# Weight sums of a Strassen product made by adding transfers

## The diff under test

VectorE no longer makes the sums. For each of the 24 pairs, ScalarE multiplies the pair in the stage buffer by -1 in place, and GpSimd then issues a transfer of 512 KB that reads the other block from HBM again and adds it into the stage buffer. Readers wait for that transfer. The sums are at other places in the list of steps, the pairs of the third product are split one half later, and the fourth lot of a round is released by the last `w_lo` that reads it and no longer by a sum.

```diff
@@ make_lots
-            freed[first + 3] = ("sum", sum_no[pair + 13])
+            freed[first + 3] = pair + 12
@@ make_steps
-        at_half = f if early else max(f, min(f + 1, need - 2))
+        at_half = f if early else max(f, min(f + (2 if in_products(n) and c == 2 else 1), need - 2))
@@
-            for where, q in ((("split_weights", p + 1), 1), (("half", HALF_AT[(n - 1, 2, 0)]), 4),
-                             (("split_weights", p + 11), 6)):
-                i = steps.index(where) + 1
+            for where, q in (((n - 1, 1, 0), 1), ((n - 1, 2, 0), 4), ((n - 1, 3, 1), 2), ((n, 0, 2), 6)):
+                i = steps.index(("half", HALF_AT[where])) + 1
                 steps[i:i] = [("weight_sum", p + 2 * q), ("weight_sum", p + 2 * q + 1)]
-            i = steps.index(("split_weights", p + 4))
-            steps[i:i] = [("weight_sum", p + 4), ("weight_sum", p + 5)]
@@
+        s_neg = sem("s_neg")
+        s_wsum = {(chain, e): sem(f"s_wsum{chain}{e}") for chain in range(2) for e in range(2)}
+        def sum_done(eng, pair):
+            _, e, q = LOT_OF[pair]
+            chain, r = int(q == 4), order(unit_of(2 * pair))
+            eng.wait_ge(s_wsum[chain, e], 16 * (r + 1 if chain else 3 * r + (1, 2, 6).index(q) + 1))
@@ GpSimd
+            def add_weights(pair):
+                lot, e, q = LOT_OF[pair]
+                n, h, half, _ = LOTS[lot - PRODUCT[q][1] + SUMMED[q][0]]
+                row0 = UNITS[n][2]
+                rows = w_mlp_out[row0:row0 + DM, HALF_W * half:HALF_W * (half + 1)]\
+                    .rearrange("(u two p) n -> two p u n", two=2, p=P)[h][:, 2 * e:2 * e + 2, :]
+                pool.wait_ge(s_neg, SUM_NO[pair])
+                pool.dma_start(stage_pair(pair), rows, accum_op=ALU.add).then_inc(s_wsum[int(q == 4), e], 16)
+            for pair in sorted(SUM_NO, key=SUM_NO.get):
+                add_weights(pair)
@@ ScalarE, high_weights
-                    act.wait_ge(s_wsum, SUM_NO[pair])
+                    sum_done(act, pair)
@@ ScalarE
+            def negate(pair):
+                lot, e, q = LOT_OF[pair]
+                if q == 4:
+                    lot_landed(act, SUMMED[q][1] + lot - PRODUCT[q][1])
+                else:
+                    act.wait_ge(s_low, pair - (8 if q == 6 else 2) + 1)
+                copy(stage_pair(pair), stage_pair(pair), scale=-1.0).then_inc(s_neg, 1)
@@ VectorE
-            def weight_sum(pair):
-                ...
-                dst = stage[LOTS[lot][3]][:, rows, :]
-                dve.tensor_tensor(dst, stage[LOTS[plus][3]][:, rows, :], stage[LOTS[minus][3]][:, rows, :],
-                                  ALU.subtract).then_inc(s_wsum, 1)
```

More of the change, by code:

```diff
@@ L182, in make_lots @@
                     sum_no[pair + 2 * q + e] = sums
-            freed[first] = ("low", pair + 14)
-            freed[first + 1] = ("low", pair + 10)
-            freed[first + 2] = ("low", pair + 8)
-            freed[first + 3] = ("sum", sum_no[pair + 13])
+            freed[first] = pair + 14
+            freed[first + 1] = pair + 10
+            freed[first + 2] = pair + 8
+            freed[first + 3] = pair + 12
             buf = a
@@ L192, in make_lots @@
                     of_pair[pair + 2 * c + e] = (len(lots), e, None)
-                freed[len(lots)] = ("low", pair + 2 * c + 2)
+                freed[len(lots)] = pair + 2 * c + 2
                 lots.append((n, c, None, buf))
@@ L510, in trunk @@
         s_low = sem("s_low")
-        s_wsum = sem("s_wsum")
+        s_neg = sem("s_neg")
+        s_wsum = {(chain, e): sem(f"s_wsum{chain}{e}") for chain in range(2) for e in range(2)}
         s_fold, s_combined = sem("s_fold"), sem("s_combined")
@@ L640, in _ @@
                 if buf in held:
-                    what, count = FREED[held[buf]]
-                    sp.wait_ge(s_low if what == "low" else s_wsum, count)
+                    sp.wait_ge(s_low, FREED[held[buf]])
                 held[buf] = lot
@@ L869, in _ @@
                     high_weights(n)
+                elif step == "weight_sum":
+                    negate(n)
                 elif step == "take":
@@ L1187, in _ @@
                     low_weights(n)
-                elif step == "weight_sum":
-                    weight_sum(n)
                 elif step == "fold":
```

## The program it belongs to

```python
h = h + cross_attention(hn, memn, w_xq[l], w_xkv[l], w_xo[l])
hn = rms_norm(h, norm_mlp[l])
a = jax.nn.relu(hn @ w_mlp_in[l])          # (512 x 1024) @ (1024 x 4096)
h = h + (a * a) @ w_mlp_out[l]             # (512 x 4096) @ (4096 x 1024)
return rms_norm(h, norm_final)
```

## Baseline

| what | before |
|---|---|
| median of 3 executions | 950.48 us (950.32 to 951.91) |
| profiled execution: time, span | 950.41 us, 948.7 us |
| TensorE busy, mean granted clock | 934.5 us (99%), 0.998 |
| VectorE busy | 552.2 us (58%) |
| ScalarE busy | 409.2 us (43%) |
| GpSimd busy | 14.4 us (2%) |
| HBM read | 89.76 MB |
| VectorE weight sums (L1022) | 24 of 1218 ns, from 641.6 to 841.2 us |

### Its profile

One profiled execution on the slowest core, in us unless ns is written; L12 is line 12 of the kernel. 1 busy time (PEld: TensorE's weight loads), 2 busy tenths in 40 slices (PEclk: granted clock), 3 DMA queues, 4 the chain that ended last, 5 costly groups with the idle time before them and its releaser, 6 DMA issues.

```text
span 948.7 us, 11934 instructions
## 1 busy us (share of the span) xinstructions
PE 934.5 (99%) x4677; PEld 762.6 (80%) x4677; DVE 552.2 (58%) x981; ACT 409.2 (43%) x678; POOL 14.4 (2%) x38
## 2 busy tenths in 40 slices
PE   7999999999999999999999999999999999999997
PEld 6878777777777878889988678998888888888886
DVE  6632676342546763778333534668847866885544
ACT  4431556344423333344434533366446445634522
POOL 4000000000000000000000000000000000000000
PEclk9999999999999999999999999999999999999999
DMA  9311221122111272343521242120531261062202
GB/s 289 123 40 64 90 89 45 46 89 89 46 44 45 89 264 80 121 135 100 189 89 45 92 174 86 48 90 0 175 137 45 89 223 45 0 218 93 89 1 88
DMA packets 44815, 92.62 MB, mean 98 GB/s; under 512 B 1772, under 2 KB 1864, under 8 KB 44760
## 3 DMA queue, kind: packets, MB, share of 16 engines
q1 hardware_dynamic: 43192, 86.54, 27.0%
q0 software_dynamic: 1568, 5.32, 1.8%
HBM read 89.76 MB, written 2.10 MB: 97 GB/s over the span
## 4 chain that ended last, share of the span: by engine, by line
PE 93%; DVE 3%; ACT 2%; DMA 1%; issue 0%; SPq 0%; ACTq 0%; DVEq 0%
PE bank L1391 69%; PE bank L1422 12%; PE bank L1595 1%; PE bank L1546 1%; PE bank L1489 1%; PE bank L1516 1%; PE bank L1501 1%; PE bank L1435 1%; DVE w_lo L1006 1%; PE bank L1533 1%; PE bank L1573 1%; PE bank L1560 1%; DMA stage<-in_w_in 1%; ACT w_hi L747 1%; PE bank L1534 0%
## 5 line engine op out<-in xcount | busy, mean ns | idle before, releaser
L1006 DVE TENSOR_TENSOR w_lo<-stage,w_hi 128x1024 fp32r<-128x1024 f32 x174 | 205.1, 1221 | 88.2 <-ACT w_hi L747 88.0
L1391 PE MATMUL bank<-act_hi,w_hi 128*128 128x512 f32 (+1 forms) x640 | 247.7, 387 | 0.1
L1391 PE MATMUL bank<-act_hi,w_lo 128*128 128x512 f32 (+1 forms) x640 | 242.7, 379 | 0.0
L1391 PE MATMUL bank<-act_lo,w_hi 128*128 128x512 f32 (+1 forms) x640 | 242.4, 379 | 0.0
L747 ACT ACTIVATE w_hi<-stage 128x1024 fp32r<-128x1024 f32 x174 | 174.3, 1051 | 98.3 <-PE bank L1391 36.5
L1391 PEld LDWEIGHTS bank<-act_hi,w_lo 128*128 128x128 f32 x640 | 120.3, 188 | 23.1
L1391 PEld LDWEIGHTS bank<-act_hi,w_hi 128*128 128x128 f32 x640 | 120.6, 188 | 21.8 <-DVE w_lo L1006 0.6
L1391 PEld LDWEIGHTS bank<-act_lo,w_hi 128*128 128x128 f32 x640 | 120.6, 188 | 21.4
L1391 PE MATMUL bank<-w_hi,act_hi 128*128 128x512 f32 (+1 forms) x264 | 103.0, 390 | 4.1 <-DVE act_lo L1213 2.7
L1391 PE MATMUL bank<-w_hi,act_lo 128*128 128x512 f32 (+1 forms) x264 | 101.2, 383 | 0.0
L1391 PE MATMUL bank<-w_lo,act_hi 128*128 128x512 f32 (+1 forms) x264 | 101.1, 383 | 0.0
(11 more groups left out here) (265 smaller groups left out, 1264.1 us busy)
## 6 DMA issues: line engine op xcount, KB each, us to landing
stage<-in_w_in SPq DMA_DIRECT2D x20, 1024.0 KB, 5.0
stage<-in_w_mlp_in SPq DMA_DIRECT2D x16, 1024.0 KB, 5.2
stage<-in_w_mlp_out SPq DMA_DIRECT2D x16, 1024.0 KB, 5.4
stage<-in_w_xkv SPq DMA_DIRECT2D x8, 1024.0 KB, 4.9
stage<-in_w_mix_out SPq DMA_DIRECT2D x4, 1024.0 KB, 5.0
stage<-in_w_xq SPq DMA_DIRECT2D x4, 1024.0 KB, 5.1
stage<-in_w_xo SPq DMA_DIRECT2D x4, 1024.0 KB, 5.0
x_tok<-in_x SPq DMA_DIRECT2D x4, 512.0 KB, 9.8
```

The costliest lines, as they stand in the source:

```text
L1006: dve.tensor_tensor(w_lo[:, r:r + 2, :], stage_pair(pair), w_hi[:, r:r + 2, :].bitcast(F32), ALU.subtract).then_inc(s_low, 1)
L1391: ins = pe.matmul(dst, still[q], moving[q], start=(k == 0 and q == 0), stop=(k == nk - 1 and q == 2))
```

## Measured

The edit hardly moved the run time (+0.42%).

| what | before | after |
|---|---|---|
| median | 950.54 us (950.32 to 951.91, 4 runs) | 955.69 us (954.27 to 956.68, 4 runs) |
| profiled execution: time, span | 950.41 us, 948.7 us | 954.27 us, 952.5 us |
| VectorE busy | 552.2 us | 525.2 us |
| ScalarE busy | 409.2 us | 431.2 us |
| GpSimd busy | 14.4 us | 43.3 us |

The ratio is 1.0042, with a 95% interval from 1.0029 to 1.0055: slower, by 0.42% or 4.0 us. VectorE gave up 27 us and ScalarE took 22 us, as the diff says. Neither bounds the kernel.

What follows compares the result with a forecast made beforehand. The prediction took TensorE to bound the kernel where the change acts: 0 gained and 0 to 1 us lost in each of three rounds, likeliest about 0.3 in all, gave 950.8 us, with a range of 949.9 to 958.0.

Steps and rivals of the forecast that it cites:

- VectorE's 29 us: 24 sums of 1.22 us leave VectorE, about 29 us; no matmul there waits for VectorE, so gain on the path 0.
- The negations are off the path: 24 negations added on ScalarE, about 1.0 us each, off the path.
- held back by 2.1 us without harm: ScalarE's take at 653.42 slips 2.1 us; `ff_lo` comes at 660.1, not 658.0; second product's last slab needs it at 660.9.
- The tight spot: Third product, three times: matmuls start at 664.3 us; its adding transfers just fit or miss by some tenths.
- the limit of about 7.6: Third product's two transfers must land about 7.6 us after each issue, by 661.9 and 663.2 us.
- the forecast limit for its landing: Third product's second transfer must land by 663.2 us, as VectorE needs 1.2 us after ScalarE's 1.0 us.
- the forecast of a miss by some tenths: At the third product, the adding transfers just fit or come some tenths of a us late.
- The estimate that an addition costs like two reads: An adding transfer reads two operands, so landing takes 6 to 8 us; a plain 512 KB by GpSimd takes 5.2.
- The sum, 0 to 1 us lost in each round and 0.3 in all: Whole kernel: 0 gained, 0 to 1 us lost in each of three rounds, likeliest 0.3 in all: 950.8 us.
- The strongest way to the other side: Adding transfers land in about 10 us, TensorE waits 2.4 us per round, 957.7 us; slower by over 0.2% had chance 0.40.
- the forecast of no change: Whole kernel: 950.8 us, no measurable change; chance 0.56 for within 0.2%.

## Afterwards

### Why the prediction held its range and missed the cause

**The main cause.** In each of three rounds the sum for the seventh product, the last of the round, is made by two transfers that GpSimd issues 1.0 us before SyncE issues the load of the round's fourth lot (a lot is one megabyte of weights). Both share the DMA engines. A packet of an adding transfer, about 2 KB, holds an engine for 181 ns, one of a plain load for 93 ns, so this load lands 10.3 to 11.6 us after its issue instead of 5.7 to 6.6. TensorE needs it for the sixth product and waits 0.32, 0.89 and 1.59 us in the three rounds. With only the last sum given back to VectorE, the other 18 pairs still made by transfers, the kernel measured 0.9998 of before; with the last sum's transfers copying and not adding, 0.9996.

The load had room for some 4 us of delay, and a second part of the change used up the end of that room. The third product's sum, which also arrives by transfer and whose splits stand one half later, holds ScalarE back, so that the last sum's transfers are issued 0.9 to 1.1 us later and the load 0.3 to 0.5 us later, counted from the start of the round's first product. With the last sum alone by transfer the loss was 0.10% (interval -0.02 to 0.22%), with all but the third product's sum by transfer 0.19% (0.07 to 0.31%), and with just the third and the seventh product's sums by transfer 0.53% (0.38 to 0.68%), at least as much as the full change with its 0.42%. The sum and the place of the splits were not changed apart, so which of the two makes the shift is not shown.

**TensorE bounds this part, and VectorE's 29 us are off its path.** Right. VectorE's busy time fell by 27 us, and the time did not fall.

**The negations are off the path, and ScalarE's first step on the last `mlp_in` result (`ff`) is held back by 2.1 us without harm.** Right in the changed kernel's trace: that step began at 655.37 instead of 653.42 us, the `ff_lo` made from it was done at 659.93 where 660.1 was forecast and 660.9 was the limit, and TensorE had no gap there. The room was small: where a second negation began about 0.9 us later, in the first round of the run that held the last sum's transfers back, TensorE lost 0.15 us.

**The tight spot is the third product, with an adding transfer landing in 6 to 8 us.** The size was right, and the place was tight, but it was not the place of the loss. The first transfer of each pair landed in 5.7 to 6.0 us and the second in 7.1 to 7.4, against the limit of about 7.6. The weights of the second were ready for their split at 663.20 us, which is the forecast limit for its landing, 663.2 us, to the last digit, and TensorE lost less than 0.1 us in all three rounds. With the third and the seventh product's sums alone by transfer it lost 0.1, 0.3 and 0.2 us here: the forecast of a miss by some tenths, beside 3.4 us of gaps ahead of the sixth product. The estimate that an addition costs like two reads fits what the queues show, 181 to 93 ns for a packet, a ratio of 1.94. The Trainium skill says in "Collectives: The Full Stack", section "The bandwidth ceiling: the fold count and why AG ≠ RS ≠ AR", that a collective whose steps add is slower than one whose steps copy because "the add needs **two source reads**", and gives a measured ratio of 1.93 between their rates; the ratio of the packet times here agrees with it, and no row here shows the reads themselves.

**The sum, 0 to 1 us lost in each round and 0.3 in all.** This step failed: the loss was 4.0 us by the ratio, 5.2 by the medians and 3.8 in the profiled executions. It priced each new transfer by whether its own data came in time, and put at nothing what it does to a load that runs beside it. The load of the fourth lot stood in the trace before: it was issued when the `w_lo` of the fourth product were done, 14.3 us after the first product, and the negations for the last sum could not come before the `w_lo` of the third product. That put both in the same microseconds. The Trainium skill says in "DMA: Bandwidth & Descriptors", section "Issuing engines are not separate DMA queues", that transfers run on the same 16 DMA engines and interleave whichever engine issued them. The run that issued the last sum's transfers only when the fourth lot had landed agrees: that load then took 5.5 to 5.6 us.

**The strongest way to the other side: 10 us to landing and TensorE waits for the third product.** The direction and the number of microseconds to landing were met, by another transfer. The last sum's transfers took 9.0 to 10.2 us at the median of a round's two, and it was still not them but the load beside them that TensorE waited for. So the forecast of no change was wrong, and it was luck that the range up to 958.0 held 955.69: its upper part was there for a rival that did not come about as told.

**What stays open.** The profiled execution, the fastest of four, shows 3.8 us, close to the 4.0 of the ratio; no trace shows the three others, at 955.68, 955.70 and 956.68 us. Two of these (955.68 and 956.68) had a mean granted clock of 0.994 against 0.998 in the profiled one, and in 44 further executions the kernel before took 950.2 to 950.6 us at 0.998 and 951.8 us or more below it, so a part of their surplus is likely the clock. The third, 955.70 us at 0.999, has no such account.

### What to carry to other kernels

Before work moves to the DMA engines, list the transfers that are already issued within some 10 us of the new ones and how late each of them may land; a transfer that is not yours may be the one that becomes late. Count an adding transfer as twice its bytes in that list. Where the room is short, keep on a compute engine the one sum whose transfer meets a load that is needed soon: of the 24 transfers the 18 for the other three sums cost nothing measurable by themselves here (0.9998 of before), and the loss came with the 6 for the last one.

### What the runs showed of the hardware

- Adding transfers alone moved 181 GB/s with the DMA engines fully busy, and plain loads 302 GB/s at a share of 0.94. Copies of the same blocks beside the load reached 355 GB/s.
- Issuing two adding transfers took GpSimd 2.41 us, about 1.2 us each, and a copy of the same size 0.74 us.
- A wait of TensorE on a semaphore that VectorE raises can show as "issue" in the chain; the other engines' timelines, 2.42 us back through `w_lo` and `w_hi` to the stage buffer, named the transfer.
- Two causes that each left the end of the kernel nearly alone cost much together: the third product's sum by transfer cost nothing measurable without the last one (0.9998 of before), the last one without it 0.10%, and both 0.53%, with one issue about half a microsecond later and another about one microsecond later.
- Part of the spread of these kernels comes from TensorE's clock between 86 and 96 us, long before the change acts. In the kernel before, 36 matmuls there took 8.28 us at a granted clock of 1.00, the higher level of 2.4 GHz. In the run with the last sum by VectorE the same 36 took 9.89 us, and from 86 to 90 us the mean granted clock was 0.61, so between that level and the one of 1.2 GHz. In both TensorE had been busy without a break since 30 us. Its first Strassen product then began 1.6 us later, and its profiled time was 952.23 us without any gap in the rounds. Of the eight traces four have the slower stretch. The windows view of the two from 60 to 100 us, before first:

```profile
60.00:100.00 40.00, 40.00 (x224) 33.05 (x223) 14.75 (x24) 15.56 (x25) 0.00 (x0) 1.00 0.16 53
```

```profile
60.00:100.00 40.00, 40.00 (x218) 32.87 (x216) 13.18 (x23) 13.98 (x23) 0.00 (x0) 0.96 0.16 53
```
